# First layer input of a two-layer trunk: split in other steps over three engines, latent weights loaded behind four tiles of x, two latent tiles multiplied between the transposes

## The edit

ScalarE now writes the high part straight from PSUM; VectorE forms scale times transposed input minus high part; GpSimd adds the shift and rounds the rest. The latent weights are loaded behind x tile 3; their high part is copied by ScalarE behind step 1, their rest is made by VectorE behind step 5. Squares and normalisations of tiles 4 to 8 stand between the steps. TensorE multiplies latent tile 0 after four steps of chunk 1, latent tile 1 after the last transpose, and the filler matmuls are gone. The second `hidden` product stands ahead of the fourth modulation product instead of the second. The factor of the mean moves from GpSimd into the squares.

```diff
@@ -230,7 +230,7 @@
         diag = [[SCR[:, 8192:8704], SCR[:, 8704:9216]], [WR[:, 4608:5120], VR[:, 4608:5120]]]
 
 
-        junk = [H[:, 16384 + 1024 * i:16384 + 1024 * (i + 1)] for i in range(2)]
+        junk = [WX[:, :], LATS[:, 512:1536]]
         junk_l = [SCR[:, 256 * i:256 * (i + 1)] for i in range(2)]
         ckc = VR[:, 4352:4608]
         vtm = split(VR[:, 0:NT * DA], NT)
@@ -373,10 +373,11 @@
                 sp.dma_start(d, src).then_inc(z_in, 16)
             for i in range(4):
                 sp.dma_start(wm[i], T["w_mod"][i]).then_inc(wm_in[i], 16)
-            sp.dma_start(w_lat_raw, T["w_lat"]).then_inc(wlat_in, 16)
             for t in range(NT):
                 src = T["x_prompt"] if t == PROMPT else T["x_sample"][t * P:(t + 1) * P, :]
                 sp.dma_start(xs[:, t, :], src).then_inc(x_in[t], 16)
+                if t == 3:
+                    sp.dma_start(w_lat_raw, T["w_lat"]).then_inc(wlat_in, 16)
             sp.dma_start(ckc, T["cache_ckv"]).then_inc(small_in, 16)
             smalls = [
                 (lat_g[:, 0:RANK], T["qg"].partition_broadcast(P)), (lat_g[:, RANK:], T["kvg"].partition_broadcast(P)),
@@ -578,7 +579,7 @@
 
             pe.wait_ge(cond_made, 1)
             for n in range(4):
-                if n == 1:
+                if n == 3:
                     pe.wait_ge(f_sin, 1)
                     hidden(fw2, FO)
                 pe.wait_ge(wm_in[n], 16)
@@ -589,27 +590,40 @@
                 last = nc.tensor.matmul(bank[:, 0, 2 * n:2 * n + 2], mod_rows[:, n * P:(n + 1) * P], sel[:, :], start=True, stop=True)
             last.then_inc(mod_T, 1)
 
-            def layer_input_T():
-
-                e = 0
-                for ch, (_, width) in enumerate(CHUNKS):
-                    tiles = range(4 * ch, 4 * ch + width // P)
-                    pe.wait_ge(x_n, tiles[-1] + 1)
-                    for k in range(KT):
-                        if e >= 6:
-                            pe.wait_ge(h_full, e - 5)
-                        for n, t in enumerate(tiles):
-                            last = nc.tensor.transpose(bank[:, 1 + e % 6, n * P:(n + 1) * P], xs[:, t, k * P:(k + 1) * P], ident[:, :])
-                        last.then_inc(x_T, 1)
-                        e += 1
-                        if ch:
-                            keep_busy(1, 7)
-
-            layer_input_T()
-            keep_busy(8, 7)
-
+            def layer_input_T(ch, ks):
+
+                a, width = CHUNKS[ch]
+                tiles = range(a // P, (a + width) // P)
+                pe.wait_ge(x_n, tiles[-1] + 1)
+                for k in ks:
+                    e = KT * ch + k
+                    if e >= 4:
+                        pe.wait_ge(h_full, e - 3)
+                    elif e == 0:
+                        pe.wait_ge(f_sin, 2)
+                    for n, t in enumerate(tiles):
+                        last = nc.tensor.transpose(bank[:, 4 + e % 4, n * P:(n + 1) * P], xs[:, t, k * P:(k + 1) * P], ident[:, :])
+                    last.then_inc(x_T, 1)
+
+            def latents(t):
+
+                pe.wait_ge(h_lo, (8, 16, 24)[t // 4])
+                if t >= 2:
+                    pe.wait_ge(l_lat, t - 1)
+                for j, (a, b) in enumerate(((0, RANK), (RANK, LAT))):
+                    last = product3(bank[:, 2 * (t % 2) + j, 0:b - a],
+                                    [([m[:, k, t * P:(t + 1) * P] for m in hT], [m[:, k, a:b] for m in w_lat]) for k in range(KT)])
+                last.then_inc(l_mm, 1)
+
+            layer_input_T(0, range(KT))
+            layer_input_T(1, range(4))
+            pe.wait_ge(mod_made, 2)
+            pe.wait_ge(wl_lo, 2)
+            latents(0)
+            layer_input_T(1, range(4, KT))
+            layer_input_T(2, range(KT))
+            latents(1)
             pe.wait_ge(h_lo, 24)
-            pe.wait_ge(wl_lo, 1)
             pe.wait_ge(small_in, 16 * 6)
             for j in range(2):
                 last = nc.tensor.transpose(bank[:, 6, j * P:(j + 1) * P], ckc[:, j * P:(j + 1) * P], ident[:, :])
@@ -623,16 +637,11 @@
                     last = nc.tensor.transpose(bank[:, 4 + t % 2, j * P:(j + 1) * P], lat[t % 2][:, j * P:(j + 1) * P], ident[:, :])
                 last.then_inc(l_T, 1)
 
-            for t in range(NT):
-                if t >= 2:
-                    pe.wait_ge(l_lat, t - 1)
-                for j, (a, b) in enumerate(((0, RANK), (RANK, LAT))):
-                    last = product3(bank[:, 2 * (t % 2) + j, 0:b - a],
-                                    [([m[:, k, t * P:(t + 1) * P] for m in hT], [m[:, k, a:b] for m in w_lat]) for k in range(KT)])
-                last.then_inc(l_mm, 1)
-                if t:
-                    lat_T(t - 1)
-            lat_T(NT - 1)
+            for t in range(2, NT):
+                lat_T(t - 2)
+                latents(t)
+            for t in (NT - 2, NT - 1):
+                lat_T(t)
             pe.wait_ge(kr_rot, 1)
             for t in range(10):
                 last = nc.tensor.transpose(bank[0:ROPE, t // 4, (t % 4) * P:(t % 4 + 1) * P], krr[:, t, :], ident[:, :])
@@ -1137,23 +1146,16 @@
                 nc.scalar.activation(f_z[0:FO, :], f_x[0:FO, :], ACT.Sin).then_inc(f_sin, 1)
 
             def square(l, t, src, dump):
-                nc.scalar.activation(dump, src, ACT.Square, accum_out=ssq[:, NT * l + t:NT * l + t + 1]).then_inc(x_sq, 1)
-
-            def layer_input():
-
-                for e in range(24):
-                    ch, k = divmod(e, KT)
-                    a, w = CHUNKS[ch]
-                    grp = ch // 2
-                    act.wait_ge(x_T, e + 1)
-                    if e >= 4:
-                        act.wait_ge(h_lo, e - 3)
-                    tmp = h_tmp[e % 4][:, 0:w]
-                    nc.scalar.activation(tmp, bank[:, 1 + e % 6, 0:w], ACT.Identity, scale=gsc[:, k, grp:grp + 1],
-                                         bias=modc[:, k, grp:grp + 1]).then_inc(h_full, 1)
-                    if e % 2 == 0:
-                        act.wait_ge(h_full, e + 1)
-                        nc.scalar.copy(hT[0][:, k, a:a + w], tmp).then_inc(h_hi, 1)
+                nc.scalar.activation(dump, src, ACT.Square, scale=1.0 / math.sqrt(D), accum_out=ssq[:, NT * l + t:NT * l + t + 1]).then_inc(x_sq, 1)
+
+            def layer_input(e):
+
+                ch, k = divmod(e, KT)
+                a, w = CHUNKS[ch]
+                grp = ch // 2
+                act.wait_ge(x_T, e + 1)
+                nc.scalar.activation(hT[0][:, k, a:a + w], bank[:, 4 + e % 4, 0:w], ACT.Identity, scale=gsc[:, k, grp:grp + 1],
+                                     bias=modc[:, k, grp:grp + 1]).then_inc(h_hi, 1)
 
             def next_input(t):
 
@@ -1221,13 +1223,22 @@
             for n in range(4):
                 act.wait_ge(wm_used, n + 1)
                 nc.scalar.copy(mod_rows[:, n * 512:(n + 1) * 512], bank[:, n, :]).then_inc(mr_cp, 1)
-            for t in range(NT):
+            def first_square(t):
                 act.wait_ge(x_in[t], 16)
                 if t >= 2:
                     act.wait_ge(x_sq, t - 1)
                 square(0, t, xs[:, t, :], junk[t % 2])
+
+            for t in range(4):
+                first_square(t)
             act.wait_ge(mod_made, 2)
-            layer_input()
+            for e in range(24):
+                layer_input(e)
+                if e < 5:
+                    first_square(4 + e)
+                if e == 1:
+                    act.wait_ge(wlat_in, 16)
+                    nc.scalar.copy(w_lat[0], w_lat_raw).then_inc(wl_lo, 1)
             def w_split_hi(j, c, used):
 
                 act.wait_ge(wr_in[j], c * 16 + 16)
@@ -1245,7 +1256,7 @@
                         act.wait_ge(l_sq, t)
                     for j in range(2):
                         last = nc.scalar.activation(junk_l[j], bank[:, 2 * (t % 2) + j, 0:RANK], ACT.Square,
-                                                    accum_out=ssq2[:, 2 * t + j:2 * t + j + 1])
+                                                    scale=1.0 / math.sqrt(RANK), accum_out=ssq2[:, 2 * t + j:2 * t + j + 1])
                     last.then_inc(l_sq, 1)
                 if t:
                     act.wait_ge(l_T, t + 1)
@@ -1529,31 +1540,32 @@
                 link(stt(f_x[0:FO, :], f_r[0:FO, :], -TWO_PI_LO, f_x[0:FO, :], ALU.mult, ALU.add))
                 tscal(f_x[0:FO, :], f_x[0:FO, :], PI_IN, -PI_IN, ALU.min, ALU.max).then_inc(f_red, 1)
 
-            def normalise(l, dst, src):
-                for t in range(NT):
-                    dve.wait_ge(x_rs, NT * l + t + 1)
-                    tscal(dst[:, t, :], src[:, t, :], rstd[:, NT * l + t:NT * l + t + 1], None, ALU.mult).then_inc(x_n, 1)
-
-            def layer_input():
-
-                for e in range(24):
-                    ch, k = divmod(e, KT)
-                    a, w = CHUNKS[ch]
-                    tmp = h_tmp[e % 4][:, 0:w]
-                    if e % 2:
```

(64 more changed lines are left out.)

## What the kernel has to compute

```python
def rmsnorm(x, g):
    xf = x.astype(jnp.float32)
    y = xf * lax.rsqrt(jnp.mean(xf * xf, axis=-1, keepdims=True) + EPS)
    return (y * g.astype(jnp.float32)).astype(x.dtype)
...
        sh_p, sc_p, gt_p = ada_params(c_ctx[None, :], w_mod[i], b_mod[i])
        sh_s, sc_s, gt_s = ada_params(c, w_mod[i], b_mod[i])
        hp = rmsnorm(xp, norm_g[i]) * (1.0 + sc_p) + sh_p
        hs = rmsnorm(xs, norm_g[i]) * (1.0 + sc_s) + sh_s
...
    proj = h @ w_in
    u_a, g_a, cq, ckv, krope, g_b = jnp.split(proj, SPLIT_E, axis=-1)
    y_a = hyena(u_a, conv_w, conv_b, (f_w1, f_b1, f_w2, f_b2, f_w3), skip)
    cq = rmsnorm(cq, qg)
    ckv = rmsnorm(ckv, kvg)
```

## Baseline

| | us |
|---|---|
| median of 3 runs | 1389.2 |
| lowest, highest | 1386.69, 1389.61 |
| the profiled execution, its span | 1385.6 |

### Its profile

One profiled execution on the slowest core, in us unless ns is written; L12 is line 12 of the kernel. 1 busy time (PEld: TensorE's weight loads), 2 busy tenths in 40 slices (PEclk: granted clock), 3 DMA queues, 4 the chain that ended last, 5 costly groups with the idle time before them and its releaser, 6 DMA issues.

```text
span 1385.6 us, 17399 instructions
## 1 busy us (share of the span) xinstructions
PE 1311.4 (95%) x6680; PEld 1028.3 (74%) x6680; DVE 693.8 (50%) x995; ACT 409.6 (30%) x724; POOL 216.8 (16%) x163
## 2 busy tenths in 40 slices
PE   6697999999999998989999999999999999999897
PEld 2597999999993345655555555478899999998685
DVE  4712323222224379776788887855423332236443
ACT  2813112121213212334444444535442111114111
POOL 1411100000001300005555545600000000000000
PEclk8799999999999999999999999999999999999999
DMA  8311233333333002240000000032121101005211
GB/s 363 132 52 35 91 110 133 115 133 115 123 132 122 0 31 98 70 144 6 7 24 6 23 0 17 16 112 92 61 90 33 32 32 32 32 33 195 108 46 61
DMA packets 30014, 105.95 MB, mean 76 GB/s; under 512 B 3691, under 2 KB 7983, under 8 KB 26640
## 3 DMA queue, kind: packets, MB, share of 16 engines
q1 hardware_dynamic: 28240, 98.25, 19.6%
q10 hardware_dynamic: 1728, 7.08, 1.3%
HBM read 88.61 MB, written 16.66 MB: 76 GB/s over the span
## 4 chain that ended last, share of the span: by engine, by line
PE 80%; DVE 10%; issue 3%; DMA 3%; ACT 2%; POOL 1%; SPq 0%; DVEq 0%; PEld 0%; POOLq 0%; ACTq 0%; PEldq 0%
PE bank L546 43%; PE bank L1006 14%; PE bank L875 6%; PE bank L900 4%; PE bank L768 2%; DVE amax_part L1785 2%; DMA SCR<-x_sample_in 2%; PE bank L856 2%; PE bank L1077 2%; PE bank L557 1%; PE bank L834 1%; DVE amax_part L1787 1%; PE bank L711 1%; POOL ssq L2035 1%; PE bank L911 1%
## 5 line engine op out<-in xcount | busy, mean ns | idle before, releaser
L546 PE MATMUL bank<-H_r,WR_r 128*128 128x384 f32 x1728 | 353.0, 336 | 1.4 <-DVE H_r L1953 1.2
L546 PEld LDWEIGHTS bank<-H_r,WR_r 128*128 128x128 f32 x1728 | 302.7, 188 | 6.2 <-issue 4.3
L546 PE MATMUL bank<-H_r,SCR_r 128*128 128x384 f32 x480 | 161.2, 336 | 0.0
L2089 POOL TENSOR_TENSOR fw<-fw,SCR 128x1024 f32<-128x1024 f32 x54 | 131.2, 2429 | 65.5 <-ACT SCR L1409 64.8
L1409 ACT ACTIVATE SCR<-bank 128x512 f32<-128x512 f32 x144 | 83.3, 597 | 107.3 <-PE bank L875 80.2
L1006 PE MATMUL bank<-H_r,WR_r 128*128 128x512 f32 x432 | 101.4, 397 | 5.4 <-ACT bank L1140 5.4
L2035 POOL TENSOR_SCALAR ssq<-ssq 128x1 f32<-128x1 f32 (+1 forms) x36 | 16.0, 445 | 570.4 <-ACT bank L1140 471.4
L546 PE MATMUL bank<-H_r,WX_r 128*128 128x384 f32 x384 | 100.1, 342 | 3.3 <-PEq L645 3.3
L1006 PEld LDWEIGHTS bank<-H_r,WR_r 128*128 128x128 f32 x432 | 82.8, 192 | 23.7 <-issue 6.2
L1589 DVE SCALAR_TENSOR_TENSOR SCR<-bank,col,SCR 128x766 f32<-128x766 f32 (+1 forms) x96 | 43.0, 511 | 107.7 <-ACT SCR L1288 106.3
L546 PEld LDWEIGHTS bank<-H_r,SCR_r 128*128 128x128 f32 x480 | 90.7, 189 | 0.0
(11 more groups left out here) (311 smaller groups left out, 2091.2 us busy)
## 6 DMA issues: line engine op xcount, KB each, us to landing
WR<-w_mod_in SPq DMA_DIRECT2D x16, 1024.0 KB, 6.8
SCR<-w_in_in SPq DMA_DIRECT2D x20, 512.0 KB, 3.3
H<-w_mod_in SPq DMA_DIRECT2D x4, 2048.0 KB, 14.4
SCR<-x_sample_in SPq DMA_DIRECT2D x16, 512.0 KB, 14.6
WR<-w_io_in SPq DMA_DIRECT2D x16, 512.0 KB, 3.4
sp_rows<-SCR SPq DMA_DIRECT2D x9, 512.0 KB, 2.6
KV<-sp_rows SPq DMA_DIRECT2D x9, 512.0 KB, 7.2
H<-w_oe_in SPq DMA_DIRECT2D x2, 2048.0 KB, 12.1
```

What stands on the lines that cost most here:

```text
L546: last = nc.tensor.matmul(out, l, r, start=(n == 0), stop=(n == len(pairs) - 1))
L2089: ptt(p_acc, pT[0] if kt == 1 else p_acc, pT[kt % 3], ALU.add).then_inc(p_added, 1)
```

## A guess before measuring

TensorE was taken to limit from latent tile 2 on: 44.5 + 24 + 2.3 + 6.1 + 9 + 6 + 0.5 + 4 = 96.4, 14 us later than 82.33, plus 1 for the clock; predicted 1404 us, 80% range 1394 to 1412.

## On the chip

The edit cost 1.5% of the run time.

| | us |
|---|---|
| before, median (1386.69 to 1389.61) | 1388.38 |
| after, median of 4 runs (1408.22 to 1409.38) | 1408.47 |
| ratio after to before, 95% interval | 1.0149 [1.0137, 1.0162] |
| the profiled execution after, its span | 1406.7 |

The change costs 20 us. By the page after, TensorE is busy 2.9 us more than before (1311.4), and its share fell from 95% to 93%; GpSimd works 26 us more (216.8 before).

A forecast was written before the change was run, and what follows sets the result against it.

The forecast's parts named there:

- the clock: TensorE's products after idle time may start at the lower clock without the filler matmuls: 1 us more.
- The first transpose: Start of the input transposes: expected near 44.5 us again, with the hidden product later and VectorE's latent weight split no longer ahead.
- the first transpose of chunk 1: Counted from the first transpose: ScalarE's steps, squares and weight copy, then VectorE's split and normalisations, allow it at 24 us.
- 2.3 us of transposes: Chunk 1's first four transposes, ahead of latent tile 0 on TensorE, take 2.3 us; the tile then takes 6.1.
- GpSimd's 1.5 us per add: GpSimd's 512-wide add in the input steps should cost 1.5 us, as its 64-partition one does.
- the steps behind tile 0: The remaining twelve input steps, behind GpSimd's add, take about 9 us before latent tile 1.
- The stop behind tile 1: Cache transposes come only after latent tile 1; ScalarE's squares of tile 0, inverse root and scaling leave TensorE idle about 4 us.
- The way to a faster time: Steps at ScalarE's pace beside two tiles, modulation 2 us earlier, latent tile 2 near 78: 1385 us; chance of faster 0.08.

## Looking back

### Why the prediction was right, and where its sizes were off

The forecast was a slowdown to 1404 us with a range of 1394 to 1412; the kernel took 1408.5. Its argument was that from latent tile 2 on TensorE sets the pace, so that only the moment of that tile counts: 82.33 us before, forecast 96.4, plus 1 for the clock. It was 103.04, with a tile of 6.99 us instead of 6.04 behind it.

The main cause of the measured 20 us is that the change puts serial work in front of what TensorE waits for: the weight split and GpSimd's adds among the steps, the hidden product ahead of the modulation, the cache copy ahead of tile 0's squares. TensorE, waiting and without its filler matmuls, then also runs its first tiles partly at the lower clock. Three edits of the changed kernel, each alone, show it: with the latent weights loaded and split ahead of the modulation again it took 6.1 us less; with ScalarE squaring tile 0 before it copies the cache tile, 5.6; with the second hidden product back in its place, 3.4. All three together gave 1395.1 us, 13.4 less. With these three, the old split of the steps, without GpSimd's adds, gave another 3.8 (1391.3 us); alone it gave 1.7, which is not clear of noise. The last 3 us over the kernel before stay unseparated among the squares and normalisations between the steps, the large early pieces and the missing filler matmuls. They are a net, since the changed kernel also has the paired inverse roots, which made the kernel before 3.7 us faster.

Step by step:

- The first transpose was forecast to stay near 44.5 us, the later hidden product and the weight split taken off VectorE about cancelling. It came at 45.19, so the sum of the two was right. With the product alone put back it came at 39.88, so the product's move cost 5.3 us. With the product and the early split both put back (and tile 0 squared first) it came at 42.99, so the split taken off VectorE gave 3.1 there; but with only the early split put back it came at 45.26, so behind the late product it gave nothing. Paired inverse roots, which the forecast did not count, gave 1.2 us in the kernel before (43.29 against 44.51). These starts are of one profile each, and equal programs differ there by up to 1.6 us.
- From there to the first transpose of chunk 1 the forecast had 24 us; it was 22.3. Squares, ScalarE's copy of the weights (3.81 us, forecast 3.9) and VectorE's split of them (4.68 us) stand in one row there. With the split three steps later those transposes came 4.5 us earlier, but the time was no better (1409.8 us), because GpSimd's adds, on which tile 0 also depends, are blocked wherever it stands.
- Tile 0 was taken to follow 2.3 us of transposes; it came 5.6 us after their start. It waited for GpSimd, whose add beside VectorE's split had taken 6.24 us instead of 1.58. These 3.3 us were not in the sum.
- GpSimd's 1.5 us per add was right: 1.58. So were the steps behind tile 0, forecast at 9 us and 9.3 by the trace.
- The stop behind tile 1 was right in place and size: 3.6 us, forecast 4; it went with ScalarE's order alone.
- The term that was mis-sized is the clock: 1 us in the sum. Tiles 0, 1 and 2 took 7.79, 8.15 and 6.99 us instead of 6.04 each, 4.8 us in all, and the transposes ahead of tile 2 took 1.11 instead of 0.44. How much of it the filler matmuls would have saved is not shown.

The forecast of tile 2, 96.4 us, was thus 6.6 us early: 3.3 for the unforeseen wait for GpSimd and 4.5 for the lower clock ahead of tile 2 (3.8 in tiles 0 and 1, 0.7 in the transposes), less 1.2 in the other terms. The mechanism was right and the two sizes came out low; the range was wide enough for both.

The way to a faster time that the forecast gave a chance of 0.08 needed steps at ScalarE's pace beside the early tiles and a modulation 2 us earlier. Neither occurred: ScalarE was idle for 9.4 us behind tile 0, and modulation was ready at 42.5 us, 3.6 later than before (38.8). But parts of the change do help. With the early tiles put back behind the transposes it was 5.4 us slower still (1413.8 us). In the kernel before, paired inverse roots alone gave 1384.4 us, and with two early tiles and tile 0 squared first as well, tile 0 in quarters and placed where ScalarE still has blocks in hand, 1375.3; the same with tile 0 in one piece at the change's place (a kernel that leaves out part of tile 0's latents, at the same amount of work) gave 1385.1.

### What to carry to other kernels

Work that fills an engine's idle time pays only if it does not stand in front of what the slowest chain needs next. Here small pieces, placed where the next engine had blocks in hand, gave 1375.3 us, and one large piece placed earlier 1385.1 us; size and place were changed together, so try both. Ask of serial preparation (here the weight split) what stands beside and behind it in either place: moved among the steps it cost 6.1 us; where it stood before, it cost the start of the transposes about 3 us with the hidden product in its old place, and nothing with it late. When one of several engines in a step takes twice as long as the others, the split of a step over more engines can lengthen the stage although each of the others has less to do. And price idle gaps on TensorE twice, as the gap and as the products behind it at the lower clock, above all when the change also removes the matmuls that filled them.

### What the runs showed of the hardware

- GpSimd's one-input add over 128x512 took 1.58 us, while VectorE's copy of that shape in the kernel before took 0.42 and its operation from PSUM in the changed kernel 0.75. The Trainium skill, GPSIMD Engine Reference, section "4.1 Engine selection", calls one-input work on GpSimd roughly line-rate; the measured 1.58 us decides here.
- GpSimd's add beside VectorE's 4.7 us split, which has two SBUF inputs, took that much longer. In the changed kernel an add of 1.58 us took 6.24; in the kernel before an add over 128x1, 0.75 us elsewhere in the stage, took 4.68 beside the same split.
- Tile 0 came behind 3.5 to 3.7 us of transposes, with a longer idle time ahead of them, in every variant of the changed kernel with tile 0 between the transposes. Where TensorE then also waited for GpSimd (1.9 to 5.9 us) the tile took 7.78 to 8.94 us, at granted clocks of 0.67 to 0.78; where it went on without a wait, with the old split of the steps, it took 6.18 and 6.05 us, at 0.99 and 1.00. Within the first group the time does not follow how early the tile came: 8.87 and 8.94 us in two kernels where it came 5.3 and 7.7 us earlier than in the changed kernel (7.79), but 7.78 where it came 10 us earlier. So part of a gain upstream can be lost to the clock: of the 7.7 us, 6.5 were left at tile 2.
- The 32 small modulation matmuls took 5.50 us in the profile before and 6.99 in that of the kernel before with paired inverse roots, whose program is the same up to there; they took 7.00 in the profile after. The third modulation product, at the same place of equal programs (the changed kernel, and those with one later edit each), took from 1.92 to 3.46 us; so a start that differs by 1.6 us between two profiles of kernels with equal programs up to there is no effect of an edit.
